# First MoE weight loaded as pairs of chunks with two rows per partition, and bias products ahead of the list's read

### What is the reference?

```python
logits = (xf @ w_router + b_router).astype(F32)
top_v, top_i = lax.top_k(logits, TOP_K)          # 4 of 32
gates = jax.nn.softmax(top_v, axis=-1)
...
h = xb @ w1[e] + b1[e]                           # w1[e]: 1024 x 2048
x_glu = jnp.minimum(h[:, 0::2], 7.0)
x_lin = jnp.clip(h[:, 1::2], -7.0, 7.0)
a = x_glu * jax.nn.sigmoid(1.702 * x_glu) * (x_lin + 1.0)
y = a @ w2[e] + b2[e]                            # w2[e]: 1024 x 1024
ff = segment_sum(y * gate, token)                # then x1 = LN(alpha * x1 + ff)
```

### What does the change do?

1. The first weight comes in four loads of 2 MB, each into two neighbouring slots: partition p takes rows 2p and 2p+1 of 256 rows, 16 KB side by side. So the tokens are turned by alternate columns of each quarter. A pair is reloaded when both its chunks are used; chunk 0, which was loaded one expert further ahead than the others, now comes with chunk 1.
2. A token list is read by one transfer that repeats the 32 rows four times, not by four transfers.
3. On the way to the experts, the ranks stand between the halves of the output projection, the last turned tile goes to banks 0 and 1, the last gates and their turn come before the order of the experts, and the read of the first list on VectorE stands after two of the five tiles of bias products, not before them all.

```diff
-W1 = [3, 4, 5, 0, 1, 2, 6, 7]
+W1 = [6, 0, 2, 4]
...
+            def load_first(e, m):
+                sp.dma_start(pair(m), w1[0, bass.ds(e, 1), 2 * P * m:2 * P * m + 2 * P, :].rearrange(
+                    "e (p k) n -> p (e k n)", k=2)).then_inc(slot_in[W1[m]], 16)
...
-            for c in range(2):
-                sp.wait_ge(unit_mm, chunk_units(9 + c))
-                load_chunk(0, c, W1[c])
...
-            for c in range(6, 12):
-                load_chunk(0, c, (W1 + W2[0])[c])
+            load_first(0, 0)
+            for d in range(4):
+                load_second(0, d, W2[0][d])
...
-            for c in range(2, 6):
-                load_chunk(0, c, W1[c])
+            for m in range(1, 4):
+                load_first(0, m)
...
-                for c in range(4):
-                    src = table[bass.ds(e, 1), :, 0:n, :] if first is None else table[bass.ds(e, 1), :, bass.ds(first, n), :]
-                    sp.dma_start(raw[a][32 * c:32 * c + 32].rearrange("p g w -> p (g w)"),
-                                 src.rearrange("e i g w -> (e i) (g w)")).then_inc(list_in[m % 2], 16)
+                src = table[bass.ds(e, 1), :, 0:n, :] if first is None else table[bass.ds(e, 1), :, bass.ds(first, n), :]
+                sp.dma_start(raw[a].rearrange("p g w -> p (g w)"),
+                             src.rearrange("e i g w -> e i (g w)").to_broadcast([4, 32, 4 * n])).then_inc(list_in[m % 2], 16)
...
-                    for k in range(EARLY[a], 8):
-                        first_used(j, a, k)
-                        load_chunk(e1, k, W1[k])
-                        if k == EARLY[a]:
+                    for m in range(4):
+                        first_used(j, a, 2 * m + 1)
+                        load_first(e1, m)
+                        if m == 0:
...
-                    for k in range(EARLY[(a + 1) % ROUND]):
-                        first_used(j, a + 1, k)
-                        load_chunk(e2, k, W1[k])
...
             for i in range(1, NT + 1):
                 project(i, 0)
+                if i >= 2:
+                    rank_tokens(i - 2)
                 project(i, 1)
                 if i < NT:
                     turn_rows(i + 1)
                 turn_x1(i - 1)
-                if i >= 2:
-                    rank_tokens(i - 2)
...
-                        ins = tr(bank(6 + g // 2)[:, o:o + P], xg[i][:, P * u:P * u + P], ident)
+                        ins = tr(bank(6 + g // 2)[:, o:o + P], xg[i][:, u::2], ident)
...
-            def first_product(a, k, s, arrived):
-                pe.wait_ge(slot_in[s], arrived)
+            def first_product(a, k, arrived):
+                pe.wait_ge(slot_in[W1[k // 2]], arrived)
...
-                                 slot(s)[:, 512 * t:512 * t + 512], start=(k == 0), stop=(k == KT - 1))
+                                 pair(k // 2)[:, 2048 * (k % 2) + 512 * t:2048 * (k % 2) + 512 * t + 512], start=(k == 0), stop=(k == KT - 1))
...
-            read_list(0, 0, 64, [16 * PRIME] * 4)
             dve.wait_ge(x1_out, 16 * (NT + 1))
             for tt in range(NT + 1):
+                if tt == 2:
+                    read_list(0, 0, 16, [16 * PRIME] * 4)
```

More of the change, by code:

```diff
@@ L264, in rowpair, with pair @@
             return slot(s).rearrange("p (k n) -> p k n", k=2)
+        def pair(m):
+            return ring[:, W1[m]:W1[m] + 2, :].rearrange("p s n -> p (s n)")
         def slot(s):
@@ L439, in landed_w1 @@
         def landed_w1(n, k):
-            return n * 16 + (BEFORE[W1[k]] + 16)
+            return n * 16 + (BEFORE[W1[k // 2]] + 16)
         def landed_w2(j, a, c):
@@ L470, in _, with load_second @@
                 sp.dma_start(rowpair(s % STREAM), w_out_v[:, 2 * i:2 * i + 2, :]).then_inc(slot_in[s % STREAM], 16)
[L472 to L479, removed]
+            def load_first(e, m):
+                sp.dma_start(pair(m), w1[0, bass.ds(e, 1), 2 * P * m:2 * P * m + 2 * P, :].rearrange(
+                    "e (p k) n -> p (e k n)", k=2)).then_inc(slot_in[W1[m]], 16)
+            def load_second(e, d, s):
+                sp.dma_start(rowpair(s), w2[0, bass.ds(e, 1), 2 * P * d:2 * P * d + 2 * P, :].rearrange(
+                    "e (p k) n -> p (e k) n", k=2)).then_inc(slot_in[s], 16)
             def load_bias(e):
                 sp.dma_start(b1q[0:P:32, :], b1[0, bass.ds(e, 1), :].rearrange("e (t n) -> t (e n)", t=4)).then_inc(b1_in, 16)
-            for c in range(2):
-                sp.wait_ge(unit_mm, chunk_units(9 + c))
-                load_chunk(0, c, W1[c])
             sp.wait_ge(at_out, 2 * NT)
@@ L515, in first_used @@
             def first_used(j, a, k):
-                b = a % ROUND
                 if k == 7:
                     sp.wait_ge(l1_mm, first_group(j, a + 1))
-                elif k >= EARLY[b]:
+                else:
                     sp.wait_ge(chunk_used, j * (10 * ROUND) + (10 * a + k + 1))
-                else:
-                    sp.wait_ge(chunk_used, j * (10 * ROUND) + (10 * a - 2 + k))
                 sp.sem_inc(steps, 1)
@@ L552, in expert_loads @@
                     e2 = expert_at(n + 2)
-                    for k in range(EARLY[(a + 1) % ROUND]):
-                        first_used(j, a + 1, k)
-                        load_chunk(e2, k, W1[k])
                     for c in range(4):
                         second_used(j, a, c)
-                        load_chunk(e2, 8 + c, W2[a % 2][c])
+                        load_second(e2, c, W2[a % 2][c])
             second = expert_at(1)
             for c in range(2):
-                load_chunk(second, 8 + c, W2[1][c])
+                load_second(second, c, W2[1][c])
             sp.wait_ge(y_set, 16 * (NT + 1))
             for c in range(2, 4):
[L565 to L568, removed]
+                load_second(second, c, W2[1][c])
             for a in range(ROUND):
@@ L590, in _ @@
                     sp.sem_inc(steps, 1)
-                    for c in range(12):
-                        load_chunk(e, c, (W1 + W2[0])[c])
+                    for m in range(4):
+                        load_first(e, m)
+                    for d in range(4):
+                        load_second(e, d, W2[0][d])
             for b in range(4):
@@ L1259, in turn_x1 @@
                 pe.wait_ge(x1_done, i + 1)
-                if i:
+                if 0 < i < NT:
                     pe.wait_ge(lg_done, i)
-                if i >= 2:
-                    pe.wait_ge(place_ready, i - 1)
+                    pe.wait_ge(place_ready, i)
                 for k in range(KT):
-                    ins = tr(bank(6 + k // 4)[:, P * (k % 4):P * (k % 4) + r], X[0:r, tt, P * k:P * k + P], ident[0:r, 0:r])
+                    ins = tr(bank((6 if i < NT else 0) + k // 4)[:, P * (k % 4):P * (k % 4) + r], X[0:r, tt, P * k:P * k + P], ident[0:r, 0:r])
                 ins.then_inc(x1_mm, 1)
@@ L1272, in logits @@
                     pe.wait_ge(router_in, 32)
+                if i == NT:
+                    pe.wait_ge(lg_done, NT)
                 for k in range(KT):
@@ L1279, in rank_tokens @@
                 pe.wait_ge(sel_ready, i + 1)
-                pe.wait_ge(x1_cp, min(i + 2, NT + 1))
+                pe.wait_ge(x1_cp, i + 1)
                 if i:
@@ L1303, in _ @@
             mm(bank(2)[0:E, E:E + 1], SUM[:, NT, :], ones[:, 0:1], start=True, stop=True).then_inc(count_mm, 1)
-            pe.wait_ge(order_hot, 1)
-            mm(bank(3)[0:1, 0:E], tokid[0:E, 0:1], hot, start=True, stop=True).then_inc(order_mm, 1)
-            mm(bank(3)[0:1, E:2 * E], rankc, ident[0:E, 0:E], start=True, stop=True).then_inc(order_mm, 1)
             pe.wait_ge(gt_ready, 1)
@@ L1311, in _ @@
             ins.then_inc(gt_mm, 1)
+            pe.wait_ge(order_hot, 1)
+            mm(bank(3)[0:1, 0:E], tokid[0:E, 0:1], hot, start=True, stop=True).then_inc(order_mm, 1)
+            mm(bank(3)[0:1, E:2 * E], rankc, ident[0:E, 0:E], start=True, stop=True).then_inc(order_mm, 1)
             pe.wait_ge(gt_cp, 1)
@@ L1371, in ahead @@
                     if not last and k < EARLY[nxt]:
-                        first_product(nxt, k, W1[k], landed_w1(n + 1, k))
+                        first_product(nxt, k, landed_w1(n + 1, k))
                 for k in range(EARLY[a], KT):
-                    first_product(a, k, W1[k], landed_w1(n, k))
+                    first_product(a, k, landed_w1(n, k))
                     if k == TURN and not last:
@@ L1394, in _ @@
             for k in range(EARLY[0]):
-                first_product(0, k, W1[k], landed_w1(0, k))
+                first_product(0, k, landed_w1(0, k))
             with pe.Fori(0, ROUNDS - 1) as j:
@@ L1407, in _ @@
                     pe.wait_ge(y_done, group + 2)
-                    extra = [q * 16 + (BEFORE[W1[k]] + 16 * (E + 1)) for k in range(KT)]
+                    extra = [q * 16 + (BEFORE[W1[k // 2]] + 16 * (E + 1)) for k in range(KT)]
                     for k in range(KT):
-                        first_product(0, k, W1[k], extra[k])
```

(18 more changed lines are left out.)

### What did one profiled run look like?

The page is one execution under the profiler, slowest core; times in us unless marked ns, Lnnn a source line. Parts: engine busy times, 40 slices in busy tenths (PEclk is TensorE's granted clock), DMA queues, the critical chain, the costliest instruction groups (busy, mean ns, idle before and its releaser), DMA issues.

```text
span 1586.2 us, 32649 instructions
## 1 busy us (share of the span) xinstructions
PE 1409.1 (89%) x12980; PEld 704.1 (44%) x12980; DVE 429.6 (27%) x1004; ACT 205.8 (13%) x504; POOL 334.1 (21%) x329
## 2 busy tenths in 40 slices
PE   7999998897878999988899988899988989989881
PEld 5778776684442434323344333334333334333330
DVE  2212444434464212212032122121221212211125
ACT  0103000233000111101111011111111101111010
POOL 5322200001132222211122211213112212122012
PEclk9999896558876999999999999999999999999995
DMA  9264002204034899999999999999999999999953
GB/s 303 58 121 78 27 27 90 80 1 171 19 133 172 322 407 405 402 406 410 410 386 408 402 408 411 409 401 356 405 411 407 404 412 398 411 405 406 416 211 113
DMA packets 109733, 460.89 MB, mean 291 GB/s; under 512 B 34226, under 2 KB 51902, under 8 KB 60416
## 3 DMA queue, kind: packets, MB, share of 16 engines
q1 hardware_dynamic: 82320, 425.44, 66.8%
q0 software_dynamic: 26672, 31.20, 8.6%
q10 hardware_dynamic: 592, 2.13, 0.3%
HBM read 442.21 MB, written 22.37 MB: 293 GB/s over the span
## 4 chain that ended last, share of the span: by engine, by line
PE 33%; DMA 22%; DVE 6%; SPq 6%; issue 2%; ACT 0%; DVEq 0%; POOLq 0%
DMA ring<-in_w_moe_dram 21%; PE PS L1337 17%; PE PS L1359 13%; SPq L474 3%; DVE mix L1877 2%; SPq L504 1%; PE PS L1350 1%; DVE qmT L1882 1%; DVE qmT L1884 1%; PE PS L1329 1%; DVE qmT L1881 1%; DVE qmT L1878 1%; PE PS L1319 1%; SPq L478 1%; SPq L508 0%
## 5 line engine op out<-in xcount | busy, mean ns | idle before, releaser
L1337 PE MATMUL PS<-ring,mix 128*32 128x512 f32 x5376 | 609.5, 600 | 63.4 <-DMA ring<-in_w_moe_dram 52.5
L1337 PEld LDWEIGHTS PS<-ring,mix 128*32 128x32 f32 x5376 | 164.2, 110 | 468.2 <-issue 337.8
L755 POOL DMA_INDIRECT expert_rows<-mix,smalls x84 | 133.6, 1591 | 785.3 <-issue 539.2
L1877 DVE TENSOR_TENSOR mix<-PS,kn 128x512 f32<-128x512 f32 x84 | 58.1, 691 | 598.0 <-PE PS L1337 592.8
L1359 PE MATMUL PS<-ring,mix 128*32 128x256 f32 x3328 | 187.0, 380 | 0.0
L1359 PEld LDWEIGHTS PS<-ring,mix 128*32 128x32 f32 x3328 | 104.7, 110 | 69.5 <-issue 0.5
L746 POOL DMA_INDIRECT mix<-x_rows,smalls x84 | 88.1, 1049 | 64.6 <-issue 32.9
L1022 PE MATMUL PS<-xT,ring 128*128 128x280 f32 x384 | 93.3, 404 | 0.0
L1010 PE MATMUL PS<-ring,xT 128*128 128x256 f32 (+1 forms) x400 | 92.9, 394 | 0.2 <-ACT kmT L826 0.2
L925 ACT COPY mix<-PS 128x512 f32<-128x512 f32 (+1 forms) x48 | 24.1, 535 | 527.3 <-PE PS L1329 527.3
L1022 PEld LDWEIGHTS PS<-xT,ring 128*128 128x128 f32 x384 | 73.6, 193 | 20.2 <-DVE mix L1471 1.5
(11 more groups left out here) (370 smaller groups left out, 1060.2 us busy)
## 6 DMA issues: line engine op xcount, KB each, us to landing
ring<-in_w_moe_dram SPq DMA_DIRECT2D x320, 1024.0 KB, 23.9
xT<-in_w_moe_dram SPq DMA_DIRECT2D x32, 1024.0 KB, 25.7
X<-in_w_moe_dram SPq DMA_DIRECT2D x32, 1024.0 KB, 27.9
ring<-in_w_in_dram SPq DMA_DIRECT2D x9, 1024.0 KB, 17.6
ring<-in_w_out_dram SPq DMA_DIRECT2D x4, 1024.0 KB, 8.9
X<-in_x_prompt_dram SPq DMA_DIRECT2D x4, 512.0 KB, 5.8
ring<-in_state_mlstm_C_dram POOLq DMA_DIRECT2D x1, 2048.0 KB, 16.3
ring<-in_w_in_dram SPq DMA_DIRECT2D x8, 256.0 KB, 6.8
```

The lines of the kernel that those rows point to most:

```text
L755: nc.gpsimd.indirect_dma_start(out=y_blocks, out_offset=bass.IndirectOffsetOnAxis(ap=lists[a][:, g, 1:2].bitcast(U32), axis=0), in_=ysb[g] ...
L1337: ins = mm(bank(BANK0[a] + g)[32 * t:32 * t + 32, :], xgT[XBUF[a][g]][:, P * (k % 2) + 32 * (k // 2):P * (k % 2) + 32 * (k // 2) + 32], sl ...
L1877: link(V.tensor_tensor(ht, bank(BANK0[a] + g), b1b, ALU.add))
```

### How fast was the old version?

| | before |
|---|---|
| time, median of 3 runs | 1589.08 us (1583.16 to 1590.9) |
| profiled execution: its own time, its span | 1588.0 us, 1586.2 us |
| mean granted TensorE clock | 0.922 |
| PE busy | 1409.1 us, 89% |
| DVE, ACT, POOL busy | 27%, 13%, 21% |
| moved | 460.89 MB, mean 291 GB/s |
| loads of expert weights | 384 of 1024 KB |

### What was predicted before the run?

The prediction took the experts as bound by transfers, with the DMA engines busy throughout at 404 GB/s. Its sum was 1589 - 12 - 4 + 2 = 1575 us, range 1560 to 1590.

### Faster or slower?

Run time went up by 2.4%.

The kernel after takes 1627.49 us in the median of four runs (1620.95 to 1633.35), the kernel before 1589.99 us beside it. The ratio is 1.0244, with a 95% interval of 1.0194 to 1.0293: 2.4% slower.

The account below looks back on a forecast made before the run.

Parts of the forecast that it names:

- The experts are bound by transfers: Experts, two thirds of the time: DMA engines busy throughout at 404 GB/s, so only what the change takes from them counts.
- The danger: Experts: chunk 0, released after chunk 1, waits in the queue; 1 us per expert, 1607 us; called unlikely, slower given 0.12.
- 12 us fewer for closing packets: Experts: 17 transfers become 10, 112 closing packets fewer per expert; 8 to 17 us saved over 32 experts, 12 taken.
- the cost of a 1 KB packet of the gathers: Other queue: 77 ns per 1 KB packet, 41 ns at the load queue's rate, so 36 ns for the packet itself.
- 4 us ahead of the experts: Before the experts: bias products run on while the list is in flight; 4 us saved, with the three issues saved.
- 2 us lost behind the last load: End of the experts: the last load holds two chunks, so TensorE has twice the work behind it; 2 us lost.

### Why was the prediction wrong?

I predicted 1575 us and faster; 1627 us was measured. The main cause is the late request for the next expert's chunk 0, behind 4 MB of second weight in the queue. With this alone put into the kernel before (1 MB loads, chunk 0 released and issued with chunk 1) it took 1623.3 us beside 1586.5 us, ratio 1.0243. With this alone taken out of the kernel after (chunk 0 loaded by itself, an expert further ahead; the other three pairs left as 2 MB loads) it took 1573.0 us, ratio 0.9915.

How it costs time. The next expert's chunk 0 comes on TensorE before the turn of the present expert's activations. After the change its load (pair 0, which brings chunks 0 and 1) is asked for when this expert's chunk 1 is used, and lands 16.7 us later. Until then TensorE stands; then come the activations, the second products and the next chunk 1, and only that asks for the next pair 0. A landing and 16 to 17 us of work on TensorE in one closed loop make about 33 us. The experts have unequal work on TensorE (two to four groups) and equal bytes, 12 x 1024 KB, which are 31.1 us at 404 GB/s; so for most experts the loop is hardly longer than the transfers, and 21 of 30 took 31.7 to 33.9 us after, 16 of 30 before (from one expert's bias load to the next one's). The loss is where an expert had been shorter: before, a two-group expert behind a four-group one took 25.3 us, since its weights were already there; after, 33.6 us. The one ahead of the four-group expert went from 35.0 to 42.2 us; there 5.4 us in which TensorE waits for nothing that the profile shows, at the end of a round of eight, fall into the loop too. These neighbours of the four-group experts, seven of 30, lost 36.8 of the 55.4 us. Time in hand from a long expert could no longer be used by a short one.

Point by point:

- "The experts are bound by transfers, so the change counts there only by what it takes from the DMA engines." This is the step that failed. A stretch is bound by transfers only as long as there are requests in the queue and nobody waits for one particular load. I priced the bytes and the packets, and not the loop from a slot's release to the load's use. The whole stretch of the experts grew by 55.4 us, while the rate of all transfers between 650 and 1500 us fell from 404 to 382 GB/s for want of requests.
- The danger was named, and mis-priced. I wrote that chunk 0 would stand in the queue, gave it 1 us per expert and 1607 us, and called it unlikely since the engines would stay busy. They did not (0.44 and 0.41 of the time busy in two windows of 6 us of a four-group expert, where the kernel before is at 0.95 or more in every such window of that expert), and it cost 1.8 us per expert in the mean. The times for the sum were in front of me: first products of about 13 us in a two-group expert against 4 MB + 2 MB at 404 GB/s, 15.6 us, in the queue. The Trainium skill, page "DMA: Bandwidth & Descriptors", section "Two DMAs through the same engine are not ordered", says that descriptors of one queue of an engine start in order. The traces agree: pair 0 landed 16.7 us after its issue behind 4 MB that were not needed before it; with the four second-weight loads issued behind pair 0, and no other change, the kernel took 1590.6 us, ratio 1.0026.
- "12 us fewer for closing packets", those that end a transfer. Not seen in the kernel after. The load queue had 50,030 packets and 94.0% of 16 engines for 328.21 MB before, 31,718 packets and 89.5% for 310.52 MB after: 0.940 x 13,600 / 328.21 = 38.9 us of engine time per MB before, 39.2 after. Part of it may be there once the loop is gone. With the first weight loaded as before and the list's four transfers made one (three transfers fewer per expert), the experts took 967.7 us, before 968.1. With chunk 0 loaded by itself and the other pairs kept (six fewer) they took 960.8 us, at 38.5 us per MB, but the whole times of these two kernels, 1576.7 and 1573.0 us, have overlapping intervals. I had put the cost of a 1 KB packet of the gathers on a closing one, and no run shows what a closing packet costs.
- "4 us ahead of the experts." The direction was right mostly by luck. The first expert began 11.4 us earlier, and with the parts ahead of the experts and the single list read alone the kernel was 9.8 us faster (1576.7 against 1586.5 us). But the term that I had priced, bias products that no longer wait for the list, brought only 1.4 us: from the first to the end of the last they took 19.0 us before and 17.5 after. The other 10.0 us come from their earlier start, at 471.3 and not 481.3 us, for which I had given nothing; the products for the ranks ahead of them were done sooner. Which of the moves brought how much of that was not tried.
- "2 us lost behind the last load", since two chunks instead of one would be left to multiply. Not seen: at the end of the experts after the change the chain of waits goes through TensorE and not through a load.
- TensorE's clock, which I had left out, adds to it. The granted clock was 0.99 of full (2.4 GHz) between 650 and 1500 us before and 0.94 after; behind a stall of 5.5 us the products ran partly at half speed, 1.2 GHz, and took 5.39 us in place of 3.64. Four useless products put into that stall, in the two-group experts, made the kernel 11 us faster (1616.7 us) and the experts 16 us shorter in the trace, so a fifth to three tenths of the 55 us went through the clock. How much the clock cost behind the stalls of the three-group experts, which got no such products, was not tried. The Trainium skill, page "TensorE: Matmul & The Clock Gate", section "HAM oscillation — how this bites in real kernels", describes such a loop: after each wait for a load TensorE starts again throttled. The trace agrees for stalls of 5.5 us; with waits of at most 3.0 us, in the kernel before, the clock stayed at 0.99.

What stays open: the kernel after lost 55.4 us in the experts, and chunk 0's late release with 1 MB loads 40.2 us. The other 15 us, a difference between single traces, would belong to the loads in pairs, and their cause is not known. That pair 0 has 1 MB more to land does not explain them: chunk 0 landed 17.0 us after its issue with 1 MB loads, pair 0 16.7 us.

### What carries over to other kernels?

- Merging two loads also merges their releases and their arrivals: the pair is asked for when the later slot is free, and is there when its last byte is. Where one half is used ahead of the rest, keep it alone, and merge the others: here that was 1573 us against 1627 us.
- In a stretch bound by transfers, check besides the bytes each load's loop: from its release, through what is queued ahead of it, to its first use. Where work per step is unequal and bytes are equal, slack must be able to pass from step to step.
- Issue in the order of need. Four loads moved behind a more urgent one gave back 37 us of the 1627, though the urgent one was released no earlier.

### What did the runs show of the hardware?

- Packets of 16 KB per partition were no cheaper per byte than those of 8 KB within what the runs can tell: 38.9 us of engine time per MB before, 39.2 with all first-weight loads in pairs, 38.5 with three of four pairs.
- Useless products can shorten a kernel. Four of 128x512 in each of 15 two-group experts, 55 us of TensorE's busy time in all, made it 11 us faster: behind the stall the same products took 3.64 us, not 5.39, and the granted clock between 650 and 1500 us was 0.98 of full, not 0.94.
